# The experts' down projection of the latents as seven half products, two at a time on 64 columns

## The chip, the cores and the metric

The kernel runs on one core of a Trainium2 chip. The metric is the device time of one execution in microseconds (us). The core's engines are TensorE (PE in the rows; PEld are its weight loads), VectorE (DVE), ScalarE (ACT), GpSimd (POOL) and SyncE (SP). Each has a queue of its own and works through it in order; they meet at semaphores.

## The reference

One inference step of a two-layer trunk over 1024 latent and 256 context tokens of width 1024, all in float32. A layer has a block of mixers and then a mixture of experts in which each of 16 experts chooses its own tokens, 128 of the latents and 32 of the context:

```python
def expert_choice_ffn(h, w_router, w_gate, w_up, w_down):
    ...
    top_w, top_i = lax.top_k(aff.T, cap)
    xe = t[top_i]
    hid = jax.nn.silu(jnp.einsum('ecd,edf->ecf', xe, w_gate)) * jnp.einsum('ecd,edf->ecf', xe, w_up)
    ye = jnp.einsum('ecf,efd->ecd', hid, w_down) * top_w[..., None].astype(t.dtype)
    out = jnp.zeros_like(t).at[top_i.reshape(-1)].add(ye.reshape(-1, d))
```

For the latents the product of `hid` and `w_down` is, per expert, a 128x1024 matrix times a 1024x1024 one.

## The kernel before

The 16 experts of a layer are one loop of 8 turns with two experts in a turn, written out for every engine by hand. All of an expert's weights stream through a ring of six slots of 2 MB: gate and up in two column halves each (slots 0 to 3), down in two column halves (slots 4 and 5). SyncE reloads a slot when the engine that saw its last use raises `ring_free`; slots 4 and 5 are freed by VectorE behind the context tokens' product.

TensorE works through an expert in this order. Gate and up (line 1109): eight blocks m, each 2 x 8 matmuls of 128x160 (128 latents and 32 context tokens beside each other). ScalarE takes the silu of the gate (L1399), VectorE multiplies with the up half from PSUM (L1827) and writes the block to `hid`. Then TensorE turns the tokens gathered for the next expert (`gather_T`, L620), and waits for the eighth block of `hid`. The down projection of the latents follows (L1127): two column halves of 8 matmuls each, with a weight block of 128x128 and 512 moving columns, into PSUM banks 6 and 7. Each float32 matmul is two passes in the trace (32 records per expert). The context tokens' down projection (L1133) runs on 32 columns in four column groups side by side, into bank 3. In the first layer two short matmuls for the next layer's adaLN (L1140) come last.

VectorE scales the latents' result by the router's weight and the gate vector in one operation (L1833), the context one in another (L1838). GpSimd adds both to the residual in memory by indirect DMA (L1954, the scatter), waits until they have landed, and only then gathers the tokens of the next expert (L1924). In the first layer it then forms the next layer's adaLN products (`ada_tile`, L1876 to L1879: eight operations), and waits for the expert's result to scatter it. In the second layer nothing stands between the gather and the scatter. SyncE loads the adaLN weights between slots 3 and 4.

`area`, `ring`, `chain` and `LM` are regions of SBUF, `ps` is PSUM. `chain` and `LM` belong to the mixers and are idle in the experts' loop.

## Time and profile before

| | |
|---|---|
| median of 3 runs | 3757.92 us (3756.65 to 3760.47) |
| the profiled execution | 3760.47 us, its span 3758.4 us |
| busy: TensorE, VectorE, ScalarE, GpSimd | 95%, 29%, 23%, 15% of the span |
| the experts' loops | about 1016 to 1882 us and 2862 to 3728 us of the span |
| matmuls of gate and up | 1125.7 us busy |
| matmuls of the latents' down projection | 447.9 us busy |
| matmuls of the context tokens' down projection | 117.1 us busy |

Busy time is the union of an engine's records. A record of a pipelined matmul lasts longer than the distance to the next one, so the cost of a stream is read from starts, not from single durations. The timeline rows tell when an instruction (or a merged run of one line's instructions, with the count behind the x) starts and how long it lasts; the span's start is zero.

### The profile page before, as it was taken

The numbers are of one execution on the slowest core, as the hardware profiler recorded it, in microseconds if no ns is written. First come the engines' busy times: TensorE is split into PE (matmuls) and PEld (weight loads), VectorE is DVE, ScalarE is ACT, GpSimd is POOL, SyncE is SP. The second block draws the span as 40 slices with busy tenths as digits, with TensorE's granted clock in tenths as the row PEclk, the third lists the DMA queues.
The fourth block names the chain that finished last, engine by engine and source line by source line (L and its number), as shares of the span: only waits on it lengthen the run. The fifth ranks groups of instructions, "written<-read, shape, count | busy, mean of one in ns | idle before, by whom it ended". The sixth has DMA issues, their size and how long they took to land. (4 is left out here: it accounts for less than half of the span.)

```text
span 3758.4 us, 54535 instructions
## 1 busy us (share of the span) xinstructions
PE 3573.7 (95%) x22775; PEld 2547.5 (68%) x22775; DVE 1099.1 (29%) x2516; ACT 856.3 (23%) x1947; POOL 575.1 (15%) x444
## 2 busy tenths in 40 slices
PE   7999999999699999999979999999996999999996
PEld 3667667554478877887847567565445877887784
DVE  3546546112511111111136546541233111111112
ACT  3434434013300000000044444420231000000001
POOL 0211220001212322231221220200010110011000
PEclk8999999999799999999989999999997999999998
DMA  6220220142378877787541220201425777777775
GB/s 243 80 83 10 82 79 8 34 157 101 126 251 272 276 260 264 264 277 259 179 141 32 78 68 25 78 8 51 173 95 182 252 260 253 272 251 264 253 267 183
DMA packets 337572, 609.80 MB, mean 162 GB/s; under 512 B 14249, under 2 KB 89391, under 8 KB 336273
## 3 DMA queue, kind: packets, MB, share of 16 engines
q1 hardware_dynamic: 321696, 564.58, 42.6%
q0 software_dynamic: 15744, 43.26, 5.1%
q8 instruction: 108, 1.77, 0.2%
q14 instruction: 24, 0.19, 0.0%
HBM read 555.30 MB, written 53.56 MB: 162 GB/s over the span
## 5 line engine op out<-in xcount | busy, mean ns | idle before, releaser
L1109 PE MATMUL ps<-area,ring 128*128 128x160 f32 x8192 | 1125.7, 300 | 5.1 <-DMA ring<-in_w_up_dram 5.1
L1109 PEld LDWEIGHTS ps<-area,ring 128*128 128x128 f32 x8192 | 1118.4, 191 | 12.0 <-issue 12.0
L657 PE MATMUL ps<-ring 128*128 128x512 f32 (+1 forms) x1440 | 528.4, 525 | 2.0 <-POOLq L371 2.0
L1127 PE MATMUL ps<-ring,area 128*128 128x512 f32 x1024 | 447.9, 595 | 0.0
L657 PEld LDWEIGHTS ps<-ring 128*128 128x128 f32 x1440 | 272.2, 191 | 256.2 <-issue 245.4
L1399 ACT ACTIVATE area<-ps 128x160 f32<-128x160 f32 x256 | 78.0, 305 | 1523.8 <-PE ps L1109 1523.8
L1827 DVE TENSOR_TENSOR area<-ps,area 128x160 f32<-128x160 f32 x256 | 83.1, 325 | 1049.6 <-ACT area L1399 1049.6
L1127 PEld LDWEIGHTS ps<-ring,area 128*128 128x128 f32 x1024 | 191.9, 190 | 234.5 <-issue 233.7
L620 PE MATMUL ps<-cst,area 128*128 128x128 f32 x1420 | 194.5, 285 | 84.5 <-DMA area<-xnorm,curi 18.5
L1954 POOL DMA_INDIRECT xres<-area,curi x64 | 102.3, 1599 | 1126.1 <-DVE area L1833 1080.5
L1002 PE MATMUL ps<-area,ring 128*128 128x512 f32 x600 | 271.2, 601 | 2.7 <-POOLq L371 2.7
L620 PEld LDWEIGHTS ps<-cst,area 128*128 128x128 f32 x1420 | 170.2, 147 | 125.6 <-issue 42.3
L1002 PEld LDWEIGHTS ps<-area,ring 128*128 128x128 f32 x600 | 110.4, 191 | 125.8 <-issue 125.8
L865 PE MATMUL ps<-ring 128*128 128x512 f32 (+1 forms) x384 | 156.8, 524 | 0.0
L1909 POOL TENSOR_TENSOR area<-area 128x1024 f32<-128x1024 f32 x20 | 46.9, 2343 | 710.5 <-DVE area L1713 710.5
L1833 DVE SCALAR_TENSOR_TENSOR area<-ps,cur,g1b 128x1024 f32<-128x1024 f32 x32 | 41.1, 1284 | 373.8 <-PE ps L1127 373.8
L756 PE MATMUL ps<-ring 128*128 128x512 f32 x256 | 118.1, 599 | 0.0
L1133 PE MATMUL ps<-ring,area 128*32 128x256 f32 x2048 | 117.1, 381 | 0.0
L1572 DVE COPY_PREDICATED area<-cst,ps 128x512 f32<-128x512 int32 x144 | 91.0, 713 | 68.6 <-PE ps L620 47.6
L1133 PEld LDWEIGHTS ps<-ring,area 128*32 128x32 f32 x2048 | 63.3, 110 | 62.7 <-issue 24.3
L1887 POOL COPY area<-cst 128x1280 f32<-128x1280 f32 x16 | 19.5, 1250 | 530.4 <-DVE hs L1518 530.4
L1298 ACT ACTIVATE chain<-ps,hs 128x128 f32<-128x128 f32 x160 | 60.0, 375 | 176.6 <-PE ps L888 176.6
(299 smaller groups left out, 3610.7 us busy)
## 6 DMA issues: line engine op xcount, KB each, us to landing
ring<-in_w_gate_dram SPq DMA_DIRECT2D x64, 2048.0 KB, 7.8
ring<-in_w_up_dram SPq DMA_DIRECT2D x64, 2048.0 KB, 12.7
ring<-in_w_down_dram SPq DMA_DIRECT2D x64, 2048.0 KB, 15.5
ring<-in_w_ada_dram SPq DMA_DIRECT2D x20, 2048.0 KB, 8.0
ring<-in_w_in_dram SPq DMA_DIRECT2D x48, 512.0 KB, 5.1
area<-xres SPq DMA_DIRECT2D x40, 512.0 KB, 5.2
xres<-area SPq DMA_DIRECT2D x23, 512.0 KB, 2.6
area<-cumulated SPq DMA_DIRECT2D x8, 1280.0 KB, 5.8
```

What stands on the lines that cost most here:

```text
L620: return nc.tensor.transpose(dst, src, ident[0:src.shape[0], 0:src.shape[0]])
L657: last = mm(dst[:, a:b], hw[:, j, k, :], hT[:, k, a:b], start=(k == 0), stop=(k == KT - 1))
L756: last = mm(FILL[half], hw[:, 3, k, :], hT[:, k, a:b], start=(k == 0), stop=(k == KT - 1))
L865: return mm(PAB[1][:, a:b], hw[:, 0, k, :], hT[:, k, a:b], start=(k == 0), stop=(k == KT - 1))
L1002: last = mm(ps[:, at:at + 512], yT3[:, k, P * i:P * i + P], w, start=(k == 0), stop=(k == KT - 1))
L1109: last = mm(ps[:, at:at + CAP], slot(2 * half + i)[:, k, P * (m % 4):P * (m % 4) + P], xeT[b][:, k, :], start=(k == 0), stop=(k == KT - 1))
L1127: last = mm(ps[:, at:at + BANK], hid[:, k, 0:CAPL], slot(4 + half)[:, k, :], start=(k == 0), stop=(k == KT - 1))
L1133: last = mm(ps[CAPC * j:CAPC * j + CAPC, 3 * BANK:3 * BANK + QW], hid[:, k, CAPL:CAP], slot(4 + j // 2)[:, k, at:at + QW], start=(k == 0), ...
L1399: f(sg[:, m % 2], ps[:, (4 + m % 2) * BANK:(4 + m % 2) * BANK + CAP], ACT.Silu).then_inc(E["gate_sb"], 1)
L1572: v.copy_predicated(both_ways(U, a, b, s), over(partner[i], b - a), blocks(chunks(PROD[g])[:, 0:b - a], s)).then_inc(u_merged, 1)
L1827: v.tensor_tensor(hid[:, m, :], ps[:, at:at + CAP], sg[:, m % 2], ALU.mult).then_inc(E["hid_sb"], 1)
L1954: g.indirect_dma_start(out=rows_of, out_offset=bass.IndirectOffsetOnAxis(ap=curi[:, b, s:s + 1], axis=0), in_=src, in_offset=None, compute ...
```

## The change

The latents' product is written as seven half products after Strassen's scheme (the form with fifteen sums). `hid` is cut into four blocks of 64 tokens by 512, and `w_down` into four of 512 by 512. Four sums of the weight's blocks (`down_t1` to `down_t4`, 128x2048 each) are made on GpSimd between the gather (in the first layer, the adaLN products) and the scatter. Four sums of the blocks of `hid` and one for the context tokens are made on VectorE behind the eighth block of `hid`. TensorE takes two half products at a time, one on PSUM partitions 0 to 63 and one on 64 to 127, so each matmul has 64 columns of weights. The seventh is split into two column halves. The weight sum `down_t3` overwrites a block of slot 5, so the context tokens' product takes there the sum of two token blocks instead (`hid_ctx`). ScalarE copies three parts out of PSUM and moves two things across partitions, and VectorE adds the parts up in `yeL`, which is then scaled in place. Buffers move within `area`.

The core of the diff:

```diff
+        down = [ring[:, 4096 * i:4096 * i + 4096].rearrange("p (k f) -> p k f", k=KT) for i in (4, 5)]
+        down11, down21 = down[0][:, 0:HK], down[0][:, HK:KT]
+        down12, down22 = down[1][:, 0:HK], down[1][:, HK:KT]
+        down_t1, down_t2, down_t4 = (x.rearrange("p (k f) -> p k f", k=HK) for x in (
+            chain[:].rearrange("p a b n -> p (a b n)"), area[:, 2560:4608], area[:, 11328:13376]))
+        down_t3 = down12
+        hid_sums = LM[:].rearrange("p c n -> p (c n)")
+        hid_s1, hid_s2, hid_s3, hid_s4 = (hid_sums[:, 256 * i:256 * i + 256].rearrange("p (k n) -> p k n", k=HK) for i in range(4))
+        hid_ctx = hid_sums[:, 1024:1024 + HK * CAPC].rearrange("p (k n) -> p k n", k=HK)
+        hid11, hid12 = hid[:, 0:HK, LOW], hid[:, HK:KT, LOW]
+        hid21, hid22 = hid[:, 0:HK, HIGH], hid[:, HK:KT, HIGH]
+        moved = area[LOW, 18496:18496 + BANK]
...
+        bank6_low, bank6_high = ps[LOW, 6 * BANK:7 * BANK], ps[HIGH, 6 * BANK:7 * BANK]
+        part6, part4 = ps[LOW, 7 * BANK:8 * BANK], ps[HIGH, 7 * BANK:8 * BANK]
+        part2_low, part2_high = ps[LOW, 5 * BANK:5 * BANK + QW], ps[HIGH, 5 * BANK:5 * BANK + QW]
+        part1, part5 = bank6_low, bank6_high
+        part3, part7 = bank6_low, bank6_high
...
-                        for half in range(2):
-                            arrived(4 + half)
-                            at = (6 + half) * BANK
-                            for k in range(KT):
-                                last = mm(ps[:, at:at + BANK], hid[:, k, 0:CAPL], slot(4 + half)[:, k, :],
-                                          start=(k == 0), stop=(k == KT - 1))
-                        last.then_inc(E["ye_ps"], 1)
+                        def products(*parts):
+                            for k in range(HK):
+                                for dst, left, right in parts:
+                                    last = mm(dst, left[:, k], right[:, k], start=(k == 0), stop=(k == HK - 1))
+                            last.then_inc(E["ye_ps"], 1)
+
+                        pe.wait_ge(sums[b]["combined"], 1)
+                        arrived(4)
+                        arrived(5)
+                        pe.wait_ge(sums[b]["hid_summed"], 1)
+                        products((part1, hid11, down11), (part5, hid_s1, down_t1))
+                        pe.wait_ge(sums[b]["combined"], 3)
+                        pe.wait_ge(sums[b]["hid_summed"], 2)
+                        products((part6, hid_s2, down_t2), (part4, hid22, down_t4))
+                        pe.wait_ge(sums[b]["combined"], 4)
+                        pe.wait_ge(sums[b]["hid_summed"], 4)
+                        pe.wait_ge(sums[b]["part_sb"], 3)
+                        products((part3, hid_s4, down22), (part7, hid_s3, down_t3))
+                        products((part2_low, hid12, down21[:, :, 0:QW]), (part2_high, hid12, down21[:, :, QW:BANK]))
+                        pe.wait_ge(sums[b]["hid_summed"], 5)
...
-                                last = mm(ps[CAPC * j:CAPC * j + CAPC, 3 * BANK:3 * BANK + QW], hid[:, k, CAPL:CAP],
-                                          slot(4 + j // 2)[:, k, at:at + QW], start=(k == 0), stop=(k == KT - 1))
+                                tokens = hid_ctx[:, k - HK] if k >= HK and j >= 2 else hid[:, k, CAPL:CAP]
+                                last = mm(ps[CAPC * j:CAPC * j + CAPC, 3 * BANK:3 * BANK + QW], tokens,
+                                          down[j // 2][:, k, at:at + QW], start=(k == 0), stop=(k == KT - 1))
...
+                        act.wait_ge(E["ye_ps"], 1)
+                        f(yeL[b][LOW, 0:BANK], part1, ACT.Copy).then_inc(sums[b]["part_sb"], 1)
+                        f(yeL[b][HIGH, BANK:D], part5, ACT.Copy).then_inc(sums[b]["part_sb"], 1)
+                        f(moved, part5, ACT.Copy).then_inc(sums[b]["part_sb"], 1)
+                        act.wait_ge(sums[b]["lat_added"], 1)
+                        f(yeL[b][HIGH, 0:BANK], yeL[b][LOW, BANK:D], ACT.Copy).then_inc(sums[b]["part_sb"], 1)
+                        act.wait_ge(E["ye_ps"], 4)
+                        act.wait_ge(sums[b]["lat_added"], 2)
+                        f(moved[:, 0:QW], part2_high, ACT.Copy).then_inc(sums[b]["part_sb"], 1)
...
+                        dve.wait_ge(E["hid_sb"], KT)
+                        v.tensor_tensor(hid_s1, hid21, hid22, ALU.add).then_inc(sums[b]["hid_summed"], 1)
+                        dve.wait_ge(sums[b]["hid_summed"], 1)
+                        v.tensor_tensor(hid_s2, hid_s1, hid11, ALU.subtract).then_inc(sums[b]["hid_summed"], 1)
+                        dve.wait_ge(sums[b]["hid_summed"], 2)
+                        v.tensor_tensor(hid_s4, hid12, hid_s2, ALU.subtract).then_inc(sums[b]["hid_summed"], 1)
+                        v.tensor_tensor(hid_s3, hid21, hid11, ALU.subtract).then_inc(sums[b]["hid_summed"], 1)
+                        v.tensor_tensor(hid_ctx, hid[:, 0:HK, CAPL:CAP], hid[:, HK:KT, CAPL:CAP], ALU.add
+                                        ).then_inc(sums[b]["hid_summed"], 1)
...
-                        dve.wait_ge(E["ye_ps"], 1)
-                        v.scalar_tensor_tensor(out=yeL[b], in0=ps[:, 6 * BANK:8 * BANK], scalar=cur[:, b, 0:1],
+                        low1, low2, high1, high2 = yeL[b][LOW, 0:BANK], yeL[b][LOW, BANK:D], yeL[b][HIGH, 0:BANK], yeL[b][HIGH, BANK:D]
+                        added, part_sb = sums[b]["lat_added"], sums[b]["part_sb"]
+                        dve.wait_ge(E["ye_ps"], 2)
+                        dve.wait_ge(part_sb, 1)
+                        v.tensor_tensor(low2, part6, low1, ALU.add).then_inc(added, 1)
+                        dve.wait_ge(part_sb, 4)
+                        v.tensor_tensor(low2, low2, moved, ALU.add).then_inc(added, 1)
+                        dve.wait_ge(E["ye_ps"], 3)
+                        dve.wait_ge(added, 2)
+                        v.tensor_tensor(low2, part3, low2, ALU.add).then_inc(added, 1)
+                        v.tensor_tensor(high1, part7, high1, ALU.add).then_inc(added, 1)
+                        dve.wait_ge(added, 4)
+                        v.tensor_tensor(high2, high2, high1, ALU.add).then_inc(added, 1)
+                        v.tensor_tensor(high1, part4, high1, ALU.add).then_inc(added, 1)
+                        dve.wait_ge(E["ye_ps"], 4)
+                        v.tensor_tensor(low1[:, 0:QW], part2_low, low1[:, 0:QW], ALU.add).then_inc(added, 1)
+                        dve.wait_ge(part_sb, 5)
+                        v.tensor_tensor(low1[:, QW:BANK], low1[:, QW:BANK], moved[:, 0:QW], ALU.add).then_inc(added, 1)
+                        dve.wait_ge(added, 8)
+                        v.scalar_tensor_tensor(out=yeL[b], in0=yeL[b], scalar=cur[:, b, 0:1],
                                                in1=g1b[:, 0, :], op0=ALU.mult, op1=ALU.mult).then_inc(E["ye_sb"], 1)
-                        dve.wait_ge(E["ye_ps"], 2)
+                        dve.wait_ge(E["ye_ps"], 5)
...
+                        pool.wait_ge(ring_landed[4], 16)
+                        pool.wait_ge(ring_landed[5], 16)
+                        g.tensor_tensor(down_t1, down12, down11, ALU.subtract).then_inc(sums[b]["combined"], 1)
+                        pool.wait_ge(sums[b]["combined"], 1)
+                        g.tensor_tensor(down_t2, down22, down_t1, ALU.subtract).then_inc(sums[b]["combined"], 1)
+                        pool.wait_ge(sums[b]["combined"], 2)
+                        g.tensor_tensor(down_t4, down21, down_t2, ALU.subtract).then_inc(sums[b]["combined"], 1)
+                        g.tensor_tensor(down_t3, down12, down22, ALU.subtract).then_inc(sums[b]["combined"], 1)
```

In the orders below, `[waits ...]` names the semaphores of a row. The four new counts of an expert take over semaphores that other phases use: for the first expert of a turn `phase_count0` counts the weight sums (`combined`), `phase_count1` the hidden sums (`hid_summed`), `phase_count2` ScalarE's copies (`part_sb`) and `phase_count3` VectorE's adds (`lat_added`).

GpSimd in the first layer's loop before, from the second half of the adaLN products to the scatter:

```order
L1876 TENSOR_TENSOR area<-area,cond 128x1024 [waits ada_sum0]
L1877 TENSOR_TENSOR area<-area 128x512 [waits pool_step]
L1878 TENSOR_TENSOR area<-area 128x256 [waits pool_step]
L1879 TENSOR_TENSOR area<-area 128x128 [waits pool_step]
L1950 ISA [waits ada_sum0]
L1954 DMA xres<-area,curi 1280x1024 [waits ye_sb0]
L1954 DMA xres<-area,curi 5120x256 [waits ye_sb0]
L1961 ISA [waits gathered_lat1,gathered_ctx1,scattered_ctx,scattered_lat]
```

The same place after the change:

```order
L1949 TENSOR_TENSOR area<-area 128x256 [waits pool_step]
L1950 TENSOR_TENSOR area<-area 128x128 [waits pool_step]
L2022 ISA [waits ada_sum0]
L2026 TENSOR_TENSOR chain<-ring 128x2048 [waits ring_landed5,ring_landed4]
L2028 TENSOR_TENSOR area<-ring,chain 128x2048 [waits phase_count0]
L2030 TENSOR_TENSOR area<-ring,area 128x2048 [waits phase_count0]
L2031 TENSOR_TENSOR ring<-ring 128x2048
L2034 DMA xres<-area,curi 1280x1024 [waits ye_sb0]
L2034 DMA xres<-area,curi 5120x256 [waits ye_sb0]
L2041 ISA [waits gathered_lat1,gathered_ctx1,scattered_ctx,scattered_lat]
```

Four weight sums now stand between the adaLN products and the scatter; the fourth (L2031) follows the third without a wait.

VectorE before, from the hidden blocks to the scaling of the results:

```order
L1827 TENSOR_TENSOR area<-ps,area 128x160 [waits gate_sb0] x8
L1830 ISA [waits ep_go_dve1]
L1810 TENSOR_SCALAR area<-ps,A,mod 128x128 [waits xe_ps1]
L1810 TENSOR_SCALAR area<-ps,A,mod 128x128 x3
L1814 TENSOR_TENSOR area<-ps,A 128x8x32
L1817 TENSOR_TENSOR area<-area,mod 128x8x32 [waits moe_dve1]
L1833 SCALAR_TENSOR_TENSOR area<-ps,cur,g1b 128x1024 [waits ye_ps0]
L1838 SCALAR_TENSOR_TENSOR area<-ps,cur,g1b 128x256 [waits ye_ps0]
```

The same place after, to the first of the adds:

```order
L1871 TENSOR_TENSOR area<-ps,area 128x160 [waits gate_sb0] x8
L1874 TENSOR_TENSOR LM<-area 128x256 [waits hid_sb0]
L1876 TENSOR_TENSOR LM<-LM,area 128x256 [waits phase_count1]
L1878 TENSOR_TENSOR LM<-area,LM 128x256 [waits phase_count1]
L1879 TENSOR_TENSOR LM<-area 128x256
L1880 TENSOR_TENSOR LM<-area 128x128
L1883 ISA [waits ep_go_dve1]
L1854 TENSOR_SCALAR area<-ps,A,mod 128x128 [waits xe_ps1]
L1854 TENSOR_SCALAR area<-ps,A,mod 128x128 x3
L1858 TENSOR_TENSOR area<-ps,A 128x8x32
L1861 TENSOR_TENSOR area<-area,mod 128x8x32 [waits moe_dve1]
L1889 TENSOR_TENSOR area<-ps,area 64x512 [waits phase_count2,ye_ps0]
```

Five sums that read SBUF twice stand ahead of the next expert's modulation, and eight adds take the place of one reading of PSUM.

TensorE before, between the turning of the gathered tokens and the context tokens' product:

```order
L620 MATMUL ps<-cst,area 128x128 x9
L1092 ISA [waits ring_landed4,hid_sb0]
L1127 MATMUL ps<-ring,area 128x512 x8
L1092 ISA [waits ring_landed5]
L1127 MATMUL ps<-ring,area 128x512 x8
L1133 MATMUL ps<-ring,area 32x256 x32
```

TensorE after, from the end of the first pair to the context tokens:

```order
L1147 MATMUL ps<-ring,area 64x512
L1147 MATMUL ps<-chain,LM 64x512
L1147 MATMUL ps<-area,LM 64x512 [waits phase_count1,phase_count0]
L1147 MATMUL ps<-area 64x512
L1147 MATMUL ps<-area,LM 64x512
L1147 MATMUL ps<-area 64x512
L1147 MATMUL ps<-area,LM 64x512
L1147 MATMUL ps<-area 64x512
L1147 MATMUL ps<-area,LM 64x512
L1147 MATMUL ps<-area 64x512
L1147 MATMUL ps<-ring,LM 64x512 [waits phase_count2,phase_count1,phase_count0]
L1147 MATMUL ps<-ring,LM 64x512 x7
```

The two products of a pair alternate block by block, and the second and third pair wait for sums of both other engines.

## Rows read from the trace of the kernel before

**Rows 1.** The page's busy times (us, share of the span, instructions).

```profile
PE 3573.7 (95%) x22775; PEld 2547.5 (68%) x22775; DVE 1099.1 (29%) x2516; ACT 856.3 (23%) x1947; POOL 575.1 (15%) x444
```

**Rows 2.** The page's group of the latents' down projection: busy, mean ns | idle before.

```profile
L1127 PE MATMUL ps<-ring,area 128*128 128x512 f32 x1024 | 447.9, 595 | 0.0
```

**Rows 3.** Timeline, TensorE, a first-layer expert: start, length, line, count.

```profile
1180.42 35.02 PE L1109 MATMUL ps<-area,ring 128*128 128x160 f32 x256
1216.45 13.99 PE L1127 MATMUL ps<-ring,area 128*128 128x512 f32 x32
1230.38 3.66 PE L1133 MATMUL ps<-ring,area 128*32 128x256 f32 x64
1234.44 0.38 PE L1109 MATMUL ps<-area,ring 128*128 128x160 f32 x1
```

**Rows 4.** Timeline, VectorE, the eighth hidden block of that expert.

```profile
1215.97 0.33 DVE L1827 TENSOR_TENSOR area<-ps,area 128x160 f32<-128x160 f32 x1 [4.18 <-ACT area L1399]
```

**Rows 5.** Timeline, GpSimd: both scatters and the last adaLN product of that expert.

```profile
1178.04 1.62 POOL L1954 DMA_INDIRECT xres<-area,curi  x1 [28.43 <-DVE area L1833]
1181.07 1.59 POOL L1954 DMA_INDIRECT xres<-area,curi  x1 [1.42 <-DVE area L1838]
1202.95 0.45 POOL L1879 TENSOR_TENSOR area<-area 128x128 f32<-128x128 f32 x1
```

**Rows 6.** Timeline of a second-layer expert; the last row from its down loads' issues.

```profile
3025.33 35.04 PE L1109 MATMUL ps<-area,ring 128*128 128x160 f32 x256
3025.64 1.51 SPq L421 DMA_DIRECT2D ring<-in_w_down_dram  x2
3060.90 0.33 DVE L1827 TENSOR_TENSOR area<-ps,area 128x160 f32<-128x160 f32 x1 [4.18 <-ACT area L1399]
3062.79 0.41 DVE L1814 TENSOR_TENSOR area<-ps,A 128x256 f32<-128x256 f32 x1
3063.31 0.43 DVE L1817 TENSOR_TENSOR area<-area,mod 128x256 f32<-128x256 f32 x1
3078.90 0.54 PE L1109 MATMUL ps<-area,ring 128*128 128x160 f32 x2
...
DMA to landing us min/median/max: 10.6/13.4/16.3
```

**Rows 7.** Single lines: durations min/median/max in ns, first and last start, form.

```profile
L1877 POOL TENSOR_TENSOR area<-area x32: 1262/1268/1272, 1026.2 to 1848.4; 128x512 f32<-128x512 f32 x32
L1909 POOL TENSOR_TENSOR area<-area x20: 2337/2343/2348, 829.4 to 2816.0; 128x1024 f32<-128x1024 f32 x20
L1566 DVE TENSOR_TENSOR area<-ps,area x24: 412/680/681, 141.3 to 2411.8; 128x512 f32<-128x512 f32 x16, 128x256 f32<-128x256 f32 x8
L1827 DVE TENSOR_TENSOR area<-ps,area x256: 323/325/326, 1023.3 to 3703.7; 128x160 f32<-128x160 f32 x128
```

**Rows 8.** Timeline where VectorE meets GpSimd; last two: single lines.

```profile
973.55 1.89 POOL L1912 TENSOR_TENSOR area<-cst,mod 128x1024 f32<-128x1024 f32 x1
974.89 0.59 DVE L1724 TENSOR_SCALAR area<-area,small 128x16 f32<-128x16 f32 x1
...
142.19 2.32 POOL L1899 COPY area<-cst 128x2560 f32<-128x2560 f32 x1 [18.86 <-ACT area L1228]
144.12 0.99 DVE L1590 COPY_PREDICATED area<-cst,area 128x512 f32<-128x512 int32 x1
...
L1724 DVE TENSOR_SCALAR area<-area,small x20: 233/256/590, 846.2 to 2834.0; 128x16 f32<-128x16 f32 x20
L1590 DVE COPY_PREDICATED area<-cst,area x24: 417/729/994, 144.1 to 2413.6; 128x512 f32<-128x512 int32 x16, 128x256 f32<-128x256 int32 x8
```

**Rows 9.** Timeline where GpSimd meets VectorE; last: the single line.

```profile
1970.80 1.49 DVE L1545 TENSOR_TENSOR area<-area 128x1280 f32<-128x1280 f32 x1 [0.24 <-POOL area L1895]
1971.92 2.54 POOL L1897 COPY area<-cst 128x2560 f32<-128x2560 f32 x1 [1.16 <-ACT area L1228]
...
L1897 POOL COPY area<-cst x8: 2316/2317/2542, 120.9 to 2389.2; 128x2560 f32<-128x2560 f32 x8
```

More of the change, by code:

```diff
@@ L202, in trunk @@
         xeC = [area[:, 2048 + QW * i:2048 + QW * i + QW] for i in range(2)]
-        xeT = [area[:, 4096 + 1280 * i:5376 + 1280 * i].rearrange("p (k n) -> p k n", k=KT) for i in range(2)]
-        hid = area[:, 6656:7936].rearrange("p (k n) -> p k n", k=KT)
-        yeL = [area[:, 9216 + 1024 * i:10240 + 1024 * i] for i in range(2)]
-        yeC = [area[:, 11264 + QW * i:11264 + QW * i + QW] for i in range(2)]
-        sg = area[:, 13312:13632].rearrange("p (b n) -> p b n", b=2)
+        xeT = [area[:, 4608 + 1280 * i:5888 + 1280 * i].rearrange("p (k n) -> p k n", k=KT) for i in range(2)]
+        hid = area[:, 7168:8448].rearrange("p (k n) -> p k n", k=KT)
+        yeL = [area[:, 8448 + 1024 * i:9472 + 1024 * i] for i in range(2)]
+        yeC = [area[:, 10496 + QW * i:10496 + QW * i + QW] for i in range(2)]
+        sg = area[:, 11008:11328].rearrange("p (b n) -> p b n", b=2)
+        HK = KT // 2
+        LOW, HIGH = slice(0, 64), slice(64, P)
+        down = [ring[:, 4096 * i:4096 * i + 4096].rearrange("p (k f) -> p k f", k=KT) for i in (4, 5)]
[10 more added lines that the diff above has]
+        moved = area[LOW, 18496:18496 + BANK]
         ps = ctx.enter_context(nc.psum_tensor("ps", [P, 8 * BANK], F32))
@@ L303, in trunk @@
         scattered = [sem("scattered_lat"), sem("scattered_ctx")]
+        sums = [dict(zip(("combined", "hid_summed", "part_sb", "lat_added"), shared[4 * b:4 * b + 4])) for b in range(2)]
         SCAN, PREV, SEEN, last_of, visited, n = [], {}, {}, {}, {}, 0
@@ L1942, in _ @@
                         pool.sem_clear(nums(O.values()))
+                        pool.sem_clear(nums(sums[1 - b].values()))
                         for x in ("pe", "act", "dve"):
```

2 lines of the change are left out of this document (1 added, 1 removed).

## The prediction

> **What bounds the kernel now.** I read the page first: TensorE is busy for 95% of the span [rows 1], and the latents' down projection is one of its costliest groups, 448 us [rows 2]. Then I read the timeline of one expert of the first layer (its gate and up matmuls start at 1180.42) and one of the second (3025.33), all times from here on being counted from that start.
>
> In the first layer gate and up stream until 35.0, the down projection's first matmul starts at 36.03, the context tokens' at 49.96, and the next expert at 54.02 [rows 3]. Nothing is waited for: the last hidden block is written on VectorE by 35.88, 0.15 before the down projection [rows 4]. In the second layer the same block ends at 35.90 [rows 6]. So TensorE sets the end of all 32 experts, and what the change takes from or adds to its stream between 36 and 50 is the result, 32 times. An expert lasts 54.02 and 53.57. GpSimd's adaLN products end at 22.98 in this first-layer expert [rows 5].
>
> **The products on TensorE.** Before: 32 passes of 512 columns between 36.03 and 49.96, 13.93 us, or 0.435 each with the turn to the context tokens in it. After: six half products in three pairs, 4 blocks and two passes each, so 24 passes if the two of a pair run side by side, and the seventh in two halves of 256 columns, 8 passes of half the time: 24 x 0.435 + 8 x 0.218 = 12.18 us. That pairs run side by side on 64 columns no row shows. The nearest is the context tokens' product on 32 columns, with four different moving streams: 64 passes of 256 columns in 3.66 us [rows 3], 57 ns each, where one alone takes 218 by the 512-column row; 3.8 run at a time. I take the pairs at full overlap; the other end is one at a time, 24.4 us. Saved: 1.75 us.
>
> The Trainium skill (TensorE: Matmul & The Clock Gate, "Part 3: Packing small matmuls — row/col tiling") gives a 2.38-fold gain for three column tiles of 32, which speaks against this change. By that factor the stream would take 3 / 2.38 of my 12.18, about 15.4 us, a loss of 1.4 in place of the saving, and the kernel would end near 3853. The row above shows 3.8 of 4, so the trace is better than the page here.
>
> **The hidden sums on VectorE.** TensorE now waits for the first sum, behind the last hidden block. A 128x256 sum takes 0.43 (L1817), with the neighbouring 0.41 (L1814) and the 0.68 of 512 elements (L1566) as its ends [rows 6, 7]; with a wait of 0.11 on its own engine, which is what stands between L1814 and L1817 [rows 6], it ends 0.54 after the block. TensorE then starts at 36.57, 0.15 behind it as now, and 0.54 late. Behind it on VectorE four more sums and the next expert's modulation are delayed by 2 us; TensorE needs those only at 53 or later.
>
> **The matrix sums on GpSimd.** Four operations of 128x2048 with two SBUF inputs. A 128x1024 one takes 2.34, a 128x512 one 1.27 [rows 7]: 2.1 ns an element and 0.19 fixed, so 4.5 us each. Two rows of 1024 would be 4.7; a copy with one input runs at 0.9 ns [rows 9], which would make 1.9. I take 4.5, the nearest in form. With 0.1 allowed between them the four take 18.2.
>
> They start after the adaLN products in the first layer (22.98). Before that GpSimd scatters the previous expert's result, and this moves: VectorE now adds the parts up. Counted from the second pair's start, the third pair is done at 7.0; then come four adds of 0.6 to 0.7 (L1566) with a wait, two half ones of 0.4, a wait and the scaling, which I take as long as one of 1024 elements, 1.3: ready at 11.8. The next expert starts at 12.75, so the latent scatter, at -2.38 now, comes at -0.6, and the context one, at 0.65 now, behind its 1.6 at 1.3 [rows 5]. It lands amid the new down weights; I add another 0.4. ScalarE's copies lie beside this: the third pair waits for three of them, at 0.7 each 2.1 after the first pair, while the second pair lasts 3.5. With 0.2 for the waits: first weight sum at 24.25, third done at 37.9, fourth at 42.4.
>
> In the second layer nothing precedes them but the second half of the down weights, the later of two issues that take from 0.3 to 1.8 together (0.9, I take) and landing 16.3 after it, at 17.2 [rows 6]; fourth sum done at 35.5 to 35.8. That is before the hidden sums at 36.0, and TensorE waits for nothing else. So a second-layer expert gains 1.75 - 0.54 = 1.21.
>
> **What the two sums do to each other.** In the first layer the first hidden sum (36.0) falls into GpSimd's third operation. The trace shows what happens then. L1724, 16 elements wide, ends with GpSimd's 128x1024 operation in 18 of 20 cases (0.04 behind it in the row shown), and lasts 0.59 there instead of 0.23; a predicated copy of L1590, which reads SBUF twice, lasts 0.99 instead of 0.73, ending 0.60 after GpSimd's copy [rows 8]; and the other way GpSimd's copy of L1897 lasts 2.54 instead of 2.32 when it starts beside VectorE's minimum of two SBUF inputs (L1545) [rows 9]. Operations that read PSUM and SBUF once, as the hidden products do, are not lengthened: L1827 lasts 0.323 to 0.326 in all 256, with GpSimd's adaLN products beside some of them [rows 7]. So the hidden sums, with two SBUF inputs, wait for GpSimd's running operation.
>
> The Trainium skill (SBUF — State Buffer, "SBUF: two separate sides") calls this an exclusive lock that an operation holds to its end. The rows agree with it.
>
> The first hidden sum then ends 0.3 after the third matrix sum (37.9), at 38.2, and TensorE starts at 38.35. The fourth matrix sum, already queued, gets in as soon as this sum has ended, since the second hidden sum waits 0.12 for the first; it ends at 42.55. The second hidden sum ends at 42.85. TensorE's first pair is done at 38.35 + 3.48 = 41.8 and stands until 43.0. From there two pairs and the seventh product, 2 x 3.48 + 1.74 = 8.70: the context tokens start at 51.7, not 49.96. A first-layer expert loses 1.74. The first expert of that layer has no scatter before it, so its sums end before its hidden blocks do, and it gains 1.2.
>
> **Sum.** 15 x 1.74 = +26.1; -1.2; second layer 16 x -1.21 = -19.4; weights that land later there, +1.6 (0.1 each, allowed); the last scatter of each layer 0.65 later, +1.3. Together +8.4. Profiled execution: span 3758.4, time 3760.5, so 3768.9; it is the slowest of the three runs, whose median is 3757.9, so the forecast is 3766.
>
> **Rivals.**
> 1. *GpSimd keeps its fourth sum ahead of the waiting hidden sum.* The two stand one behind the other without a wait, and nothing in the trace shows VectorE waiting across such a border; against it, L1590's end suggests that VectorE gets in 0.13 before GpSimd's recorded end. The first hidden sum then ends at 42.7, TensorE starts at 42.8, context tokens at 55.0: 15 x 5.0 = 75, less 20.6, plus 2.9: +57, 3815.
> 2. *The two engines' sums don't stop each other* (faster). It decides if GpSimd's sums of 4.5 us don't hold VectorE off for their whole length, or if they last under 2.9 us each, so that all are done by 36 (a copy's rate would make 1.9). Then every expert gains 1.21 (the fourth sum at 42.4 is still before the third pair at 43.5): -39 + 1.3 = -38, 3720. Rows 8 and 9 speak against it.
> 3. *Pairs don't run side by side.* The point from which a second-layer expert loses is a stream of 13.4 instead of 12.18. One at a time, with 24.4, such an expert loses 11.0 and a first-layer one 12.8 (first pair done at 45.3, then 17.4): +378, 4136. The context tokens' rows speak against it; the Trainium skill's factor above lies between.
>
> **Chances.** My forecast 0.62, with its own range of 3750 to 3782: 0.4 in the start of the sums and 0.1 in each of them make 15 x 0.8. Rival 1 0.17, rival 2 0.15, rival 3 0.06. The range reaches down to rival 2 and up to where half of rival 1 is in: 3718 to 3812. A measurement of this kernel can tell 0.2%, 7.5 us, from no change. Of the forecast's 0.62 I put 0.06 below -7.5, 0.22 within and 0.34 above, since +8.4 is just past the bound; with the rivals: faster 0.21, within 0.22, slower 0.57.
>
> **What would show it.** In the profile after: the pairs' 512-column matmuls in about 3.45 us for 16 passes (doubled if rival 3); GpSimd's sums near 4.5 us; in the first layer the first hidden sum recorded with 1 to 2 us instead of 0.43, ending 0.3 after a GpSimd sum, the second one with about 4 us, and the fourth GpSimd sum lengthened slightly; TensorE idle near 2.3 before the first pair and near 1.2 before the second. In the second layer all sums short and an expert of about 52.3. I am wrong if first-layer experts last under 54.0, or if second-layer ones show a hidden sum waiting, which would cost up to 4.5 us each there.

## The result and the profile after

The changed kernel takes 3782.24 us (median of 4 runs, 3780.25 to 3788.5), the kernel before beside it 3758.16 (3756.65 to 3760.47): ratio 1.0065, 95% interval 1.0052 to 1.0078. It is slower by 24 us, where 8 were forecast: it lies at the upper end of the forecast's own range (3750 to 3782) and inside the whole one (3718 to 3812). The profiled execution has a span of 3779.6, 21.2 more than before. Everything below counts in such spans, and within an expert from its first gate and up matmul, as in the prediction.

The page first: busy times, and three groups (busy, mean ns of one | idle before).

```profile
PE 3534.5 (94%) x23799; PEld 2505.2 (66%) x23799; DVE 1411.3 (37%) x2932; ACT 943.4 (25%) x2107; POOL 1155.6 (31%) x572
...
L1147 PE MATMUL ps<-ring,area 128*64 128x256 f32 (+1 forms) x768 | 193.9, 476 | 49.3 <-DVE LM L1874 49.3
...
L2026 POOL TENSOR_TENSOR chain<-ring 128x2048 f32<-128x2048 f32 x32 | 144.8, 4524 | 34.4 <-DMA ring<-in_w_down_dram 30.1
L2031 POOL TENSOR_TENSOR ring<-ring 128x2048 f32<-128x2048 f32 x32 | 147.5, 4608 | 0.0
```

TensorE does 39 us less work than before [rows 1] in 21 us more time. What it gained it stands idle, and the second line says for whom: 49.3 us before the products, ended by L1874, the first hidden sum; before the change nothing stood there (0.0 in [rows 2]). The weight sums take 4.52 us each, and the last of the four (L2031) is longer on average.

An expert of the second layer shows the change as it was meant. Timeline (start, length, engine, line):

```profile
3094.12 4.53 POOL L2031 TENSOR_TENSOR ring<-ring 128x2048 f32<-128x2048 f32 x1
...
3098.30 0.32 DVE L1871 TENSOR_TENSOR area<-ps,area 128x160 f32<-128x160 f32 x1 [4.18 <-ACT area L1434]
3098.66 0.42 DVE L1874 TENSOR_TENSOR LM<-area 128x256 f32<-128x256 f32 x1
...
3099.14 0.64 PE L1147 MATMUL ps<-ring,area 128*64 128x512 f32 x1 [0.28 <-DVE LM L1874]
3099.15 0.64 PE L1147 MATMUL ps<-chain,LM 128*64 128x512 f32 x1
...
3111.32 2.14 PE L1168 MATMUL ps<-ring,area 128*32 128x256 f32 x34
```

This expert began at 3062.73. GpSimd's last weight sum ends at 35.92, the first hidden sum runs unhindered from 35.93, the pairs start at 36.41 (two rows 0.01 apart: the two halves of the columns), and the context tokens' product starts at 48.59. The seven products take 12.18 us, down from 13.93, and an expert 52.18 against 53.57. It is a narrow escape: in the layer's third to sixteenth experts the last weight sum ends between 35.79 and 36.07, at most 0.14 behind the recorded start of a hidden sum that still takes 0.42 to 0.43. In the second expert, whose weight sums began at 19.48 instead of 17.6 to 17.9, the hidden sum takes 2.03 and the expert 53.78.

Now the first-layer expert whose TensorE, VectorE and GpSimd rows answer to [rows 3 to 5]; it begins at 1183.48.

```profile
1182.94 1.62 POOL L2034 DMA_INDIRECT xres<-area,curi  x1 [13.07 <-DVE area L1904]
1184.86 1.58 POOL L2034 DMA_INDIRECT xres<-area,curi  x1 [0.30 <-issue]
1195.27 0.18 POOL L1990 COPY curi<-ix 128x2 uint32 x1 [8.82 <-remote]
...
1207.55 0.45 POOL L1950 TENSOR_TENSOR area<-area 128x128 f32<-128x128 f32 x1
1208.27 4.53 POOL L2026 TENSOR_TENSOR chain<-ring 128x2048 f32<-128x2048 f32 x1 [0.27 <-POOL area L1950]
...
1217.49 4.51 POOL L2030 TENSOR_TENSOR area<-ring,area 128x2048 f32<-128x2048 f32 x1
1221.96 4.71 POOL L2031 TENSOR_TENSOR ring<-ring 128x2048 f32<-128x2048 f32 x1
...
1219.39 2.89 DVE L1874 TENSOR_TENSOR LM<-area 128x256 f32<-128x256 f32 x1
1222.32 4.64 DVE L1876 TENSOR_TENSOR LM<-LM,area 128x256 f32<-128x256 f32 x1
...
1222.34 0.64 PE L1147 MATMUL ps<-ring,area 128*64 128x512 f32 x1 [2.74 <-DVE LM L1874]
...
1227.10 0.61 PE L1147 MATMUL ps<-area,LM 128*64 128x512 f32 x1 [1.11 <-DVE LM L1876]
...
1235.84 2.14 PE L1168 MATMUL ps<-ring,area 128*32 128x256 f32 x34
...
1239.90 0.38 PE L1130 MATMUL ps<-area,ring 128*128 128x160 f32 x1
```

Read the ends. The first hidden sum is recorded from 35.91 with 2.89 us, and ends at 38.80, 0.28 after the third weight sum. The fourth weight sum then runs to 43.19, and the second hidden sum, which begins to wait meanwhile, ends 0.29 after it, at 43.48. TensorE stands 2.74 and 1.11 us before the two pairs, the context product starts at 52.36 instead of 49.96, and the expert takes 56.42 instead of 54.02. Experts 2 to 15 of the layer take 56.35 to 57.11, mean 56.75.

One thing in these experts was not foreseen. In ten of the fifteen the first pair is much slower. Stretches of two experts (the stretch, its length, TensorE's busy time and the matmuls that started, the granted clock, then the DMA engines' share and GB/s): the first pair of the one that began at 1126.48, then that of the one above.

```profile
1165.55:1168.95 3.40, 3.40 (x10) 0.60 1.05 399
...
1222.34:1225.99 3.65, 3.65 (x16) 1.00 1.05 400
```

In nearly the same time 10 matmul records started instead of 16: for most of that stretch the granted clock is at the lower of its two levels, 1.2 GHz instead of 2.4. From the first weight sum's start to the context product it is 27.56 us in six experts of the fifteen and 27.81 to 27.94 in nine; in the tenth slow one the wait for the second hidden sum covers the loss.

### The profile page after: what moved, and what is told of

It reads as the page before. It is cut to its first block and busy times, and to the rows that moved or that the text cites. A ratio compares the mean times of both kernels' runs of the same rounds, so it can differ in the third digit from the quotient of the medians.

```text
span 3779.6 us, 57511 instructions
## 1 busy us (share of the span) xinstructions
PE 3534.5 (94%) x23799; PEld 2505.2 (66%) x23799; DVE 1411.3 (37%) x2932; ACT 943.4 (25%) x2107; POOL 1155.6 (31%) x572
## 5 line engine op out<-in xcount | busy, mean ns | idle before, releaser
L1147 PE MATMUL ps<-ring,area 128*64 128x256 f32 (+1 forms) x768 | 193.9, 476 | 49.3 <-DVE LM L1874 49.3
L1147 PEld LDWEIGHTS ps<-ring,area 128*64 128x64 f32 x768 | 74.0, 142 | 154.7 <-issue 84.8
L2026 POOL TENSOR_TENSOR chain<-ring 128x2048 f32<-128x2048 f32 x32 | 144.8, 4524 | 34.4 <-DMA ring<-in_w_down_dram 30.1
L2031 POOL TENSOR_TENSOR ring<-ring 128x2048 f32<-128x2048 f32 x32 | 147.5, 4608 | 0.0
L2028 POOL TENSOR_TENSOR area<-ring,chain 128x2048 f32<-128x2048 f32 x32 | 144.9, 4528 | 2.5
L2030 POOL TENSOR_TENSOR area<-ring,area 128x2048 f32<-128x2048 f32 x32 | 144.6, 4518 | 2.5
L1147 PE MATMUL ps<-chain,LM 128*64 128x512 f32 x256 | 133.1, 669 | 0.0
L1147 PE MATMUL ps<-area,LM 128*64 128x512 f32 x256 | 115.2, 593 | 5.5 <-DVE LM L1876 5.5
```

What stands on the lines that cost most here:

```text
L1147: last = mm(dst, left[:, k], right[:, k], start=(k == 0), stop=(k == HK - 1))
L2026: g.tensor_tensor(down_t1, down12, down11, ALU.subtract).then_inc(sums[b]["combined"], 1)
L2028: g.tensor_tensor(down_t2, down22, down_t1, ALU.subtract).then_inc(sums[b]["combined"], 1)
L2030: g.tensor_tensor(down_t4, down21, down_t2, ALU.subtract).then_inc(sums[b]["combined"], 1)
L2031: g.tensor_tensor(down_t3, down12, down22, ALU.subtract).then_inc(sums[b]["combined"], 1)
```

## The experiments

The theory (A): the loss sits in the first layer alone, since only there GpSimd's weight sums still run when VectorE's hidden sums, with two SBUF inputs, want to start. The rivals: the products or what follows them lengthen the expert; the weight sums are simply too late for the products; or the two engines' sums slow each other in another way. Ratios are to the kernel before, with 95% intervals. Where an experiment moves lines, the names in the rows tell what they are.

**The weight sums first.**

```diff
-   (adaLN products of this expert: wait ada_landed, ada_tile, ...)
    pool.wait_ge(ring_landed[4], 16)
    ...four weight sums...
+   pool.wait_ge(sums[b]["hid_summed"], 5)
+   (adaLN products of this expert)
```

Expected: 

> In the first layer GpSimd makes the four weight sums before the adaLN products instead of behind them; the adaLN products wait for the fifth hidden sum. Theory A (the prediction's: the loss sits in the first layer alone, because the weight sums begin so late there that they still run when the hidden sums want the SBUF): the first weight sum starts at about 17.7 us after the expert's first gate and up product, as in the second layer, the fourth ends at about 36, the first hidden sum lasts 0.4 to 0.5 us instead of 2.9, the first pair of products starts at 36.4 instead of 38.85, the context product at about 48.6 instead of 52.4. An expert of the first layer then takes 52.2 + 0.4 for its adaLN product = 52.6 us instead of 56.75, 15 times 4.1 = 62 us less: 3720 us. Rival B (the sums are not the cause, the seven products themselves or what stands behind them on TensorE lengthen the expert): the first layer keeps its 56.7 us and the time stays within 10 us of 3782. Rival C (the weights of the down projection land later in the first layer, so the sums start only 2 to 3 us earlier): 3745 to 3755.

Measured: 3721.91 us, ratio 0.9902 (0.9887 to 0.9916). The timeline of the expert that begins at 1228.45:

```profile
1259.31 4.53 POOL L2025 TENSOR_TENSOR ring<-ring 128x2048 f32<-128x2048 f32 x1
...
1264.37 0.42 DVE L1874 TENSOR_TENSOR LM<-area 128x256 f32<-128x256 f32 x1
...
1264.84 0.64 PE L1147 MATMUL ps<-ring,area 128*64 128x512 f32 x1 [0.28 <-DVE LM L1874]
```

The fourth weight sum ends at 35.39, half a microsecond before the first hidden sum needs the SBUF, and that sum takes 0.42. Experts 3 to 15 take 52.62 to 52.63 each, where theory A said 52.6; expert 2, whose weight sums began at 18.57 instead of 17.0 to 17.3, takes 53.36. By position alone 60 us are gone. The products themselves cost no more than forecast, and the weight sums start some 7.8 us earlier and not 2 to 3, so rivals B and C fall.

**The hidden sums with one SBUF input.**

```diff
+   other = ps[:, 3 * BANK:3 * BANK + QW].rearrange("p (k n) -> p k n", k=HK)
-   v.tensor_tensor(hid_s1, hid21, hid22, ALU.add)
+   v.tensor_tensor(hid_s1, other, hid22, ALU.add)
    (so in all five)
```

Expected: 

> The five hidden sums read their first input from a PSUM bank in place of hid (so their values are not those of the scheme); the weight sums stay where they are, late in the first layer. Each hidden sum then has one SBUF input. Theory A (a VectorE sum with two SBUF inputs waits for the running GpSimd operation): the first hidden sum lasts 0.4 us though a weight sum runs beside it, the first pair starts at 36.4, the second pair has no wait for a hidden sum and starts at about 40, the third pair waits for the fourth weight sum at 43.2 or follows at 43.6; context at about 48.6 to 48.9, an expert of the first layer 52.6 to 53 us, in all 3720 to 3727. Rival B (it is the weight sums themselves that come too late for the products, and the hidden sums only seem to wait): no change, 3782. Rival C (the sums do slow each other whatever the inputs are): the first hidden sum still lasts over 1 us, 3750 or more.

Measured: 3718.56 us, ratio 0.9892 (0.9878 to 0.9907). The expert that begins at 1173.74:

```profile
1207.85 4.55 POOL L2031 TENSOR_TENSOR area<-ring,area 128x2048 f32<-128x2048 f32 x1
1212.35 4.54 POOL L2032 TENSOR_TENSOR ring<-ring 128x2048 f32<-128x2048 f32 x1
...
1209.65 0.42 DVE L1875 TENSOR_TENSOR LM<-ps,area 128x256 f32<-128x256 f32 x1
...
1213.23 3.94 DVE L1861 TENSOR_TENSOR area<-area,mod 128x256 f32<-128x256 f32 x1
```

The weight sums run as late as in the changed kernel, and the hidden sums now pass beside them in 0.42 us. VectorE's next operation that reads SBUF twice (L1861, for the next expert, which nobody waits for) is held for 3.94 instead, until 0.28 after the fourth weight sum. So it is the pair of SBUF inputs that waits, and the late weight sums alone would cost 0 to 0.3 us an expert. This is the exclusive lock of the Trainium skill (SBUF — State Buffer, "SBUF: two separate sides"), which the trace bears out.

**Weight sums of half the length.**

```diff
-   g.tensor_tensor(down_t1, down12, down11, ALU.subtract)...
+   for part in (slice(0, 2), slice(2, 4)):
+       g.tensor_tensor(down_t1[:, part], down12[:, part], down11[:, part], ALU.subtract)...
    (so in all four, with the counts that are waited for doubled)
```

Expected: 

> Each weight sum is made in two operations of 128x1024 in place of one of 128x2048, at the same place in the program. Theory A (VectorE gets the SBUF at the border of two GpSimd operations): no wait of a hidden sum can be longer than one half, about 2.3 us. The first hidden sum lasts 0.1 to 2.3 us, the second and the third wait up to 2.3 each, so the second pair starts at about 41 to 41.5 instead of 43.6; the third pair needs the fourth weight sum, which ends near 43.6 + 0.8 for its interruptions; the context product starts at about 50, an expert of the first layer takes about 54.3 us, 15 times 2.4 = 36 us less: 3746. Rival B (GpSimd keeps the SBUF over operations that stand ready behind each other): the hidden sums wait for all of the weight sums, as long as before: 3782 or more.

Measured: 3761.01 us, ratio 1.0008 (0.9999 to 1.0017): of the 36 us expected to go, 21 went. The expert that begins at 1180.16:

```profile
1214.46 4.85 POOL L2033 TENSOR_TENSOR area<-ring,area 128x1024 f32<-128x1024 f32 x2
1219.27 5.04 POOL L2035 TENSOR_TENSOR ring<-ring 128x1024 f32<-128x1024 f32 x2
...
1216.07 1.02 DVE L1874 TENSOR_TENSOR LM<-area 128x256 f32<-128x256 f32 x1
1217.12 2.46 DVE L1876 TENSOR_TENSOR LM<-LM,area 128x256 f32<-128x256 f32 x1
1219.62 2.48 DVE L1878 TENSOR_TENSOR LM<-area,LM 128x256 f32<-128x256 f32 x1
1222.02 2.58 DVE L1879 TENSOR_TENSOR LM<-area 128x256 f32<-128x256 f32 x1
```

VectorE does get in at each border, one operation at a time, and then GpSimd takes the next half: the two alternate. Rival B falls. More sums are caught than I had counted, and TensorE waits for the fourth of them before its third pair. Experts 2 to 15 average 54.95 where I had 54.3, but not for that alone: five of them, whose weight sums begin at 24.5 to 24.9, take 53.6 to 54.0. In the other nine the weight sums begin at 25.6 to 26.3, since VectorE's longer sums in the expert ahead push back its adds and the latent scatter leaves at 0.07 instead of -0.54; four of these nine also have the lower clock in their first pair, and the nine take 54.7 to 56.4. In the second layer the eight halves end later than the four wholes did, so that the first hidden sum is caught there too (0.7 to 1.0 instead of 0.42 in experts 3 to 16, an expert 52.4 to 52.8).

**A shorter way to the scatter.** The adds behind the third pair are left out, so that the latent rows leave GpSimd earlier.

```diff
-   dve.wait_ge(E["ye_ps"], 3)
+   dve.wait_ge(E["ye_ps"], 4)
    dve.wait_ge(added, 2)
-   ...six adds, with two of their waits...
    dve.wait_ge(part_sb, 5)
-   dve.wait_ge(added, 8)
    v.scalar_tensor_tensor(out=yeL[b], in0=yeL[b], ...)
```

Expected: 

> The six adds on VectorE behind the third pair and the second part's two products are left out (so the output lacks these parts); the scaling waits for the same products. Theory A (the weight sums of the first layer start 0.7 us later than predicted because the previous expert's latent rows leave later and land later, which delays the gather and the adaLN products): the latent scatter goes out about 1.8 us earlier, the adaLN products end at about 23 instead of 24.5 us, the first weight sum starts at 23.2 instead of 24.9, and the waits that hang on it shrink by as much: about 1.6 us for each of 15 experts, 25 us, 3757. The second layer, whose weight sums end just as the hidden sums start, changes by less than 3 us. Rival B (the late start has to do with the transfers of weights, not with the moment of issue): the scatter lands as late as before, 9 to 10 us into the expert, and the time stays within 5 us of 3782.

Measured: 3761.51 us (3754.37 to 3773.2 in 12 runs), ratio 1.0012 (1.0001 to 1.0022). The expert that begins at 1175.38, and then, from 1427.22 on, the one that begins at 1391.36:

```profile
1173.50 1.62 POOL L2025 DMA_INDIRECT xres<-area,curi  x1 [11.36 <-DVE area L1895]
1176.03 1.58 POOL L2025 DMA_INDIRECT xres<-area,curi  x1 [0.92 <-DVE area L1900]
1184.62 0.19 POOL L1981 COPY curi<-ix 128x2 uint32 x1 [7.00 <-remote]
...
1197.62 4.53 POOL L2017 TENSOR_TENSOR chain<-ring 128x2048 f32<-128x2048 f32 x1 [0.27 <-POOL area L1941]
...
1427.22 4.49 POOL L2022 TENSOR_TENSOR ring<-ring 128x2048 f32<-128x2048 f32 x1
...
1427.26 4.73 DVE L1874 TENSOR_TENSOR LM<-area 128x256 f32<-128x256 f32 x1
...
1432.05 1.11 PE L1147 MATMUL ps<-ring,area 128*64 128x512 f32 x1 [4.58 <-DVE LM L1874]
```

The scatters leave at -1.88 and 0.65 instead of -0.54 and 1.38, the next gather's copy comes at 9.24 instead of 11.79, and the first weight sum starts at 22.24 instead of 24.79. So the start does hang on the scatter, and rival B falls as it was put. The start moved by 2.5, more than the 1.7 expected: the context scatter leaves 0.73 earlier, and from there to the copy it takes 8.59 instead of 10.41. What shortens that way, the earlier latent scatter or the weights that are under way beside it, no run here separates. Twelve of experts 2 to 15 take 53.95 to 54.33. Three of the layer's experts lost 5 us again, though: there the fourth weight sum began 0.04 to 0.09 us before the first hidden sum, which then waited for all of it, and the first pair ran at the lower clock. Where the weight sums began 0.05 us later, VectorE came first. The profiled execution is the fastest of the twelve (3754.37); how many experts are caught in the others is not shown.

**The adaLN products right behind the weight sums.** As the first experiment, without the wait:

```diff
-   pool.wait_ge(sums[b]["hid_summed"], 5)
    (adaLN products of this expert)
```

Expected: 

> As e1_sums_first, but the adaLN products stand right behind the weight sums with no wait in between, so they begin at about 35.5 us, just ahead of the first hidden sum at 35.9. Theory A (VectorE's sum waits for whichever GpSimd operation runs and gets in at its end): the first adaLN product, 1.91 us long, holds the first hidden sum until about 37.4, TensorE starts at about 37.5 instead of 36.4; the second hidden sum waits for the next one (1.3 us), which the first pair of products hides. An expert of the first layer takes 53.7 us instead of 52.6, 15 times 1.1 = 17 us more than e1_sums_first: 3739. Rival B (only the long weight sums keep VectorE out, or only since they touch the same weights): as e1_sums_first, 3722. Rival C (GpSimd keeps the SBUF over all adaLN products): the first pair starts at about 40 to 45, 3780 or more.

Measured: 3738.32 us, ratio 0.9945 (0.9931 to 0.9959); experts 2 to 15 take 53.5 to 54.1. The expert that begins at 1176.16:

```profile
1211.81 1.91 POOL L1947 TENSOR_TENSOR area<-area,cond 128x1024 f32<-128x1024 f32 x1
...
1212.07 1.93 DVE L1874 TENSOR_TENSOR LM<-area 128x256 f32<-128x256 f32 x1
```

The first adaLN product ends at 1213.72, the first hidden sum 0.28 later. So an adaLN product that runs at 35.9 is waited for as a weight sum is, and only the one that runs. Rivals B and C fall.

**Pairs in another order.** The first pair is 1 and 4, which needs no hidden sum, then 6 and 5, then 3 and 7; with the weight sums first.

```diff
-   products((part1, hid11, down11), (part5, hid_s1, down_t1))
-   products((part6, hid_s2, down_t2), (part4, hid22, down_t4))
+   products((part1, hid11, down11), (part4, hid22, down_t4))
+   products((part6, hid_s2, down_t2), (part5, hid_s1, down_t1))
    products((part3, hid_s4, down22), (part7, hid_s3, down_t3))
    (with the waits moved to match, and other PSUM banks for 7 and 2)
```

Expected: 

> As e1_sums_first, and the products are paired otherwise: first 1 and 4, which need no hidden sum, then 6 and 5, then 3 and 7, with other PSUM banks for 7 and 2. Theory A (the 0.51 us between the last block of hid and the first pair are the first hidden sum and its semaphore): the first pair starts 0.15 us behind the last block, as the down products of the kernel before, at 36.03 instead of 36.39; the other pairs follow without a gap, the context product at about 48.2. 0.36 us less in each of 32 experts: 12 us less than e1_sums_first, 3710. Rival B (a copy or an add that frees a bank is late behind one of the later pairs): the gain is given back at the third pair or at the second part's products, 3720 to 3740, with a wait on ScalarE or VectorE in TensorE's rows there.

Measured: 3706.27 us, ratio 0.9859 (0.9843 to 0.9874): 1.4% faster than the kernel before, 2.0% faster than the change as it was made. TensorE in the expert that begins at 1172.13:

```profile
1206.99 1.25 PE L641 MATMUL ps<-cst,area 128*128 128x128 f32 x10
1208.28 0.64 PE L1147 MATMUL ps<-ring,area 128*64 128x512 f32 x1
```

The first pair follows the transposes for the next expert within 0.04 us: nothing is waited for any more. That is 0.24 us an expert (52.38 and 51.93), less than the 0.36 expected. The expectation read the 0.15 between the last block and the down projection of the kernel before as a wait for the block, but TensorE was still turning tokens there (beside [rows 3 and 4]):

```profile
1215.28 1.25 PE L620 MATMUL ps<-cst,area 128*128 128x128 f32 x10
```

The down projection began 1.17 us behind the start of this row, the first pair here 1.29; why the pair begins 0.12 later is open. The new order also spares two experts whose weight sums begin late (18.56 and 19.50). Expert 2 of the first layer and expert 2 of the second have their first hidden sums held for 1.16 and 2.07 us, about as in the first experiment (1.16 and 2.20), but they take 52.38 and 51.93 instead of 53.36 and 55.65, since the first pair waits for no hidden sum. The rest of the gain over the first experiment, about 4 us, lies outside the experts: they begin 2.5 us earlier and the stretch between the layers is 1.7 us shorter, for which no run shows the order to be the cause.

**One half after the other.**

```diff
-   for k in range(HK):
-       for dst, left, right in parts:
+   for dst, left, right in parts:
+       for k in range(HK):
```

Expected: 

> Each pair's four passes of one half are issued first and then the four of the other half, in place of one by one in turn; nothing else is changed. Theory A (two passes on different 64 columns run beside each other only if they stand next to each other in the order): of each eight passes only those at the border overlap; the stream of the seven products takes about 21 us (all 64 passes alone 24.4, less seven borders of 0.43) instead of 12.2, so 9 us more in each expert, in the first layer less the 1.3 us wait for the second hidden sum: 3782 + 290 - 20 = about 4050 us. Rival B (TensorE runs whatever stands in its queue on free columns): no change, 3782.

Measured: 3856.69 us, one run. Between the theories. The first pair of a second-layer expert; chain,LM are the other half's passes:

```profile
3143.42 2.36 PE L1147 MATMUL ps<-ring,area 128*64 128x512 f32 x5 [0.28 <-DVE LM L1874]
3145.19 0.64 PE L1147 MATMUL ps<-chain,LM 128*64 128x512 f32 x1
3145.61 0.59 PE L1147 MATMUL ps<-ring,area 128*64 128x512 f32 x1
3145.67 0.59 PE L1147 MATMUL ps<-chain,LM 128*64 128x512 f32 x1
```

Of the eight passes of the first half (0.43 apart) four run alone; the other half's first starts with the fifth, though three of the first half's still stand ahead of it in the order. From there both halves are busy, the second lagging by four passes, beside the next product of the first. So an expert loses the lag once, 1.77 us, not at every change of halves. It loses 0.39 more before the third pair, which begins 0.15 behind ScalarE's last copy here; the copies come later too. Together with some small gaps this makes 2.3 us (54.48 instead of 52.18). The passes needn't stand next to each other, as theory A had it, nor can they be any distance apart, as rival B had it.

**Something for TensorE to do in the wait.**

```diff
+   if l + 1 < DEPTH:
+       for k in range(3):
+           mm(ps[:, 7 * BANK:8 * BANK], hid[:, k, 0:CAPL], down11[:, k], start=True, stop=True)
    pe.wait_ge(sums[b]["hid_summed"], 1)
```

Expected: 

> The changed kernel with three throwaway matmuls of 128 columns in each expert of the first layer, put where TensorE waits for the first hidden sum; they take 3 x 0.86 = 2.6 of the 2.9 us and their results are overwritten. Theory A (the granted clock falls to 0.5 at the start of the first pair in 9 of 15 experts because TensorE stood idle for about 2.9 us before): no first pair of the first layer shows passes 0.85 us apart, and the context product starts 27.56 us after the first weight sum in each of the 15 experts, where it was 27.8 to 27.9 in nine of them. That is 3 us less, against 2.2 more in the layer's first expert, which has no wait to fill: 3781, no difference by time. Rival B (the clock falls for another reason, such as the burst of weight transfers at that place): as many slow first pairs as before.

Measured: 3787.4 us, one run; TensorE in one expert:

```profile
1221.61 2.84 PE L1155 MATMUL ps<-ring,area 128*128 128x512 f32 x6
1224.37 0.64 PE L1147 MATMUL ps<-ring,area 128*64 128x512 f32 x1
```

All fifteen experts now have 27.55 to 27.58 us from the first weight sum to the context product, and no first pair has its passes 0.85 apart. The lower clock follows the idle time, and rival B falls. Experts 2 to 15 gain 0.15 each on average, since their weight sums start where they did. The run is 5 us slower than the changed kernel all the same. The first expert, with no wait to fill, loses 2.6, much as forecast. The second expert of the second layer, where no filler stands, loses 2.2: its weight sums began 0.52 later, its first hidden sum took 2.56 instead of 2.03, and its first pair ran at a granted clock of 0.63 over 3.4 us instead of 1.00. The stretch between the layers is 2.75 longer, for which this one run shows no cause. The filler shows no gain by time here.

## Why the prediction was right, and what it mis-sized

Right by sign and by mechanism; too small by 13 us of span, one and a half times the 8.4 that it forecast. One part was luck: the second layer's gain needed the last weight sum to end before the first hidden sum, and it ended 0.3 us later than forecast, only just early enough in all experts but one. By its own steps:

- **Bound and products.** Right: 12.18 us forecast, 12.18 measured, pairs at full overlap. Rival 3 is out. The Trainium skill gives a factor of 2.38 for three column tiles of 32 (TensorE: Matmul & The Clock Gate, "Part 3: Packing small matmuls — row/col tiling"), which by the prediction's estimate would have made 15.4; the measurement decides, and two tiles of 64 gain two-fold here.
- **Hidden sums.** 0.54 us late was forecast, 0.36 is right: the first sum starts 0.04 behind the last block, not 0.11, and TensorE 0.06 behind the sum, not 0.15. The 0.15 was misread: before the change TensorE was busy with the next expert's transposes up to that start, so it shows no wait for the block. A second-layer expert gains 1.39 instead of 1.21, the layer's experts 20.8 us instead of 17.8.
- **Matrix sums.** 4.5 us forecast, 4.52 measured. In the second layer they were to be done at 35.5 to 35.8; they were at 35.79 to 36.07, and in the layer's second expert at 37.67, where the hidden sum lost 1.6 us.
- **The conflict.** Right step by step: the first hidden sum behind the third weight sum, the fourth one in between, the second hidden sum behind that. From the first weight sum to the context product 27.45 us were forecast and 27.56 measured. Rival 1 (GpSimd keeps the SBUF across the border) is ruled out by the end of the first hidden sum above (38.80, while the fourth weight sum still had to run) and by the experiment with halves, rival 2 (no conflict) by the one with an input in PSUM.
- **The mis-sized term: when the weight sums start.** Forecast 24.25, measured 24.92 on average over 15 experts. The context scatter leaves at 1.38, 0.73 later than before (I had 0.65); but from there to the next gather's copy it took 10.41 instead of 9.62 (from [rows 5] to the row of before below), and the 0.4 that I allowed for a landing amid the down weights was half of the 0.79. Since the hidden sums wait for a sum under way, each 0.1 of a later start is 0.1 of a later expert: 0.67 x 15 = 10 us. The experiment with fewer adds shows the link in the other direction.

```profile
1190.69 0.19 POOL L1919 COPY curi<-ix 128x2 uint32 x1 [8.03 <-remote]
```

- **Not in the sum: the clock.** 0.25 to 0.38 in nine experts, 3.1 us.
- **The ends of the layers** cost 3.4 us (1.55 and 1.85) instead of 1.3. The 1.55 and the 0.9 by which the experts begin earlier are no larger than what the profiled executions differ by in places that the change hardly touches: from the first layer's last context product to the second layer's first expert they take 982.1 to 987.8 us, and the first expert begins at 1012.1 to 1016.2.

Together: first layer's experts 2 to 16 lose 15 x 2.73 = 41.0 (forecast 26.1), its first gains 1.5 (1.2), the second layer's gain 20.8 (17.8), the ends cost 3.4 (1.3), and the experts begin 0.9 earlier: +21.2.

What none of my cases had is how uneven the price of the start is. For first-layer experts of the changed kernel, of the weight sums first and of the fewer adds, over the 52.62 of one that doesn't wait (the wait of the second hidden sum and the lower clock are in it):

| first weight sum starts | GpSimd's operation at 35.9 | lost, us |
|---|---|---|
| 17.0 to 17.3 | none | 0 |
| 18.57 | end of the fourth sum | 0.7 |
| 22.1 to 22.2 | all of the fourth sum | 6.5 to 6.7 |
| 22.2 to 22.7 | end of the third | 1.3 to 1.7 |
| 24.7 to 25.2 | half of the third | 3.7 to 4.5 |

An error of 0.1 us at 22.2 would have been 5 us an expert.

## What to carry to other kernels

Before work is put on GpSimd, list VectorE's operations with two SBUF inputs that TensorE waits for, and find which GpSimd operation runs at that moment: the price is what is left of it, and putting the long operations earlier, or one input into PSUM, takes it away. A change that gains on the bounding engine should be ordered so that its first piece needs none of the new preparations. A start time that such a price hangs on has to be worked out through every DMA on its way, with the duration of the transfer where it will then land.

## What the runs showed that was not expected

- The granted clock falls to 0.5 for some 3.4 us when TensorE has stood for 2.7 to 3.2 us with a gate and up stream of 35 us before it, in 10 of 15 experts of the changed kernel. With stands of 2.1 to 2.3 us (halves) it falls in 4 of 8, with 4.5 to 4.6 us (fewer adds) in 3 of 3 and for some 6.8 us, with 0.28 us (weight sums first) in none. With 2.6 us of other matmuls in the gap it falls in none of 15.
- At the border of two GpSimd operations the waiting VectorE operation goes first, and then GpSimd's next: one each in turn, even where GpSimd waits for nothing. Its end is recorded 0.28 after that of the GpSimd operation that held it, where alone it takes 0.42.
- The two halves of TensorE's columns run passes that stand up to about four places apart in the order.
